# A two-layer backbone kernel: the steps of layer 0's pipeline are filled anew

## The edit

Diff, cut to its core; `turn_of` only renumbers the branch tiles. The new `wdt` and `mask16` are small tables, `posR` and the others take memory that is free then.

```diff
# start, DVE: positions for four tiles in one instruction; adding them moves behind the first block
+            for h in range(2):
+                e.tensor_tensor(pr[:, :, 0:256], freqB..., P("rowv", h*4, h*4+4)..., ALU.mult)   # 128x1024
+                ... tensor_scalar x2, scalar_tensor_tensor on 128x2048; ACT: one Sin per h
+            for tb in range(3):
+                if tb: positions(tb)          # 4 tiles, 8 adds
+                ... hT of block tb
+                for ct in range(2): gated(ct, tb)
# start, PE
-            transposes(0); transposes(1); transposes(2)
+            for tb in range(3):
+                transposes(tb)
+                for ct in range(2):
+                    branch_tile(ct, tb)
             for ct in range(8 + LAG):
-                    if ct < 8:
+                    if 2 <= ct < 8:
                         branch_tile(ct, tb)
-                if ct < 8: ada(*((0, ct + 4) if ct < 2 else (1, ct - 2)))
+                if ct >= 2: ada(*ADA[ct - 2])
+                if ct == 2: tables_dt()
+                elif ct == 4: tables_sums((0, 1)); tables_sums((2, 3, 4))
+                elif ct == 6: tables_rows()
# tables_sums, PE: three bf16 parts of dtA instead of float32; five masks
+                    for s in range(3):
+                        m = e.matmul(b[:, 0:384], mask16[SUMS[i]], dtS[s], start=(s == 0), stop=(s == 2))
# DVE makes the parts (split, 3 copies and 2 subtractions) after ct 3, acs and its parts after ct 4, wdd after 5;
# ACT: softplus after ct 2, three exps of 128x384 after ct 4, rows after ct 6
# start, POOL
             for i in range(4): load(i)
+            load(4); load(5); load(6)          # three branch tiles
+            e.wait_ge(*of("xT", 2, 7))
+            e.wait_ge(*of("xs", 11))
+            ... memset rawpad, the 18 krow loads, wdt   (the krow loads stood right behind load(3))
             e.wait_ge(*of("wtab"))
+            taps(0)
+            taps(1)
+            for ct in range(2, 10):
+                load(3 + 2 * ct)
+                if ct < 9: load(4 + 2 * ct)
+                for pair in range(4): round_pair((ct - 2) * 4 + pair)
+                if ct < 8: taps(ct)
# start, SP: after the loop that queues the x tiles (not changed)
+            e.wait_ge(*of("x", 9))
# rowD is stored in ct 7; cv3 loads wait for gD(1); rows_in(0) and rows_in(1) at n = -11

# fill and scan
+        def states_at(n):
+            a, st = n // 12 + 1, n % 12
+            if a < 4 and 9 <= st:
+                return [(a, k) for k in ((0,), (1,), (2, 3))[st - 9] if a >= 0]
+            if 1 <= a and st < 4 and a <= 4:
+                return [(a - 1, k) for k in (4 + 2 * st, 5 + 2 * st)]
+            return []
# chunk_front is cut in two; the fill stands between them
-                    b = ring((2, 3), "ex", g, d, i)
+                    b = bank(2 + "fb".index(d), "ex", g, d, i)
+            def chunk_carried(n):
-                b = ring((2, 3), "E", g, i)
+                b = ring((0, 1), "E", g, i)
-                e.wait_ge(*of("h_in", g, 11))
+                e.wait_ge(*of("h_in", g, 3 if blk == 0 else 11))
-                b = ring((2, 3), "ssq", g, blk)
+                b = ring((0, 1), "ssq", g, blk)
# PE's steps; ACT and DVE follow
+            for n in range(-13, 51):
+                if 0 <= n < 48: chunk_front(n)
+                  st 0: raw(a,0,1) raw(a,0,2)      st 1: raw(a,1,0) raw(a,1,1)   st 2: raw(a,1,2)
+                  st 3: conv4(a,0) conv4(a,1)      st 4: tokens(a,0) raw(a,2,0) raw(a,2,1)
+                  st 5: tokens(a,1) raw(a,2,2) raw(a,3,0)   st 6: raw(a,3,1) raw(a,3,2)
+                  st 7: conv4(a,2) conv4(a,3)
+                if 0 <= n < 48: chunk_carried(n)
+                chunk_y(n - 1); block_squares
+                if st == 8: tokens(a, 2)
+                for g, k in states_at(n): state(g, k)
+                if st in (8, 9, 10): gate_z(a, (0, 2, 1)[st - 8])
+                if a < 3 and st == 11: raw(a + 1, 0, 0)
# ACT, new: copies the states to bf16, once per direction (was POOL L1341)
+                        e.activation(h_in[g % 2][d][:, c, :], hs[d][s], AF.Copy)
# DVE, new: decays them ahead of its addition (was POOL L1343)
+                        e.tensor_tensor(v464(hs[d][s]), v464(hs[d][s]), Etab[:, c, 1, hsl]..., ALU.mult)
# POOL keeps end_weights (L1325) in states_at's steps; diagonals(a+1) moves from st 0 to st 9,
# the D diagonal to st 10, block_gate ahead of the loads
# SP: first_states at st 4, final_state at st 0; gate_b, lng, lnb and (POOL) wv[0] at n = 41, were 38 and 37

# out and v
-                    b = ring((6, 7), "v", c, vb)
+                    b = ring((3, 6, 7), "v", c, vb)
-                    out_tile(0, c, (0, 1, 2, 3))
+                    out_tile(0, c, (0, 1, 2))
```

More of the change, by code:

```diff
@@ L576, in tensor @@
                     block_squares((n - 5) // 12, (n - 5) % 12 // 4)
-                if a < 4:
-                    if st >= 8:
-                        for k in range(3):
-                            state(a, (st - 8) * 3 + k)
-                    if st == 11:
-                        gate_z(a, 1)
-                        gate_z(a, 2)
+                if 0 <= a < 4 and st == 8:
+                    tokens(a, 2)
+                for g, k in states_at(n):
+                    state(g, k)
+                if 0 <= a < 4 and st in (8, 9, 10):
+                    gate_z(a, (0, 2, 1)[st - 8])
+                if a < 3 and st == 11:
+                    raw(a + 1, 0, 0)
             def out_tile(L_, c, banks):
@@ L764, in chunk_front, with state @@
                 e.activation(Esb[n % 2], ps[bank_of[("E", g, i)]], AF.Exp).then_inc(*up("act_scan", "read", ("E", g, i)))
+            def state(g, k):
+                if k == 0 and g >= 2:
+                    e.wait_ge(*of("off", g - 2, 11))
+                for i, (d, o) in enumerate((("f", order2), ("b", order1))):
+                    s, c, first, last = o[k]
+                    if not (first and s < 2):
+                        e.wait_ge(*(of("h0", g, d) if first else of("h", g, d, k - 1)))
+                        e.activation(h_in[g % 2][d][:, c, :], hs[d][s], AF.Copy).then_inc(*up("act_scan", "h_in_" + d, g, k))
+                        C.at[("h_in", g, k)] = C.at[("h_in_" + d, g, k)]
             def block_squares(g, blk):
@@ L787, in scalar @@
             e.activation(stat[:, 0, :], stat[:, 0, :], AF.Exp, scale=-0.5).then_inc(*up("act_branch", "brstd"))
-            tables()
-            for n in range(-12, 51):
+            for n in range(-13, 51):
                 a, st = n // 12 + 1, n % 12
@@ new lines, in vector @@
+            for tb in range(3):
+                r = 0 if tb == 0 else 1
+                if tb:
+                    positions(tb)
+                for k in range(0, 8, 2):
+                    e.wait_ge(*of("xT", tb, k))
+                    e.tensor_scalar(hT[:, k, tb * 512:(tb + 1) * 512], ps[bank_of[("xT", tb, k)]], opsc[0][:, k, r:r + 1], modT[0][:, k, r:r + 1], ALU.mult, ALU.add).then_inc(*up("dve_setup", "read", ("xT", tb, k)))
+                    C.at[("hT", tb, k)] = C.at[("read", ("xT", tb, k))]
+                for ct in range(2):
+                    gated(ct, tb)
@@ L1046, in state @@
                     return
+                for i, (d, o) in enumerate((("f", order2), ("b", order1))):
+                    s, c, first, last = o[k]
+                    if not (first and s < 2):
+                        hsl = slice(16 * i + 4 * g, 16 * i + 4 * g + 4)
+                        e.wait_ge(*of("h_in_" + d, g, k))
+                        e.tensor_tensor(v464(hs[d][s]), v464(hs[d][s]), Etab[:, c, 1, hsl].unsqueeze(2).broadcast_to([128, 4, 64]), ALU.mult).then_inc(*up("dve_state", "dec", g, d, k))
                 e.wait_ge(*of("S", g, k))
@@ L1395, in gpsimd @@
                     load(29)
[L1396 to L1402 removed]
+                if st == 9 and a < 3:
+                    diagonals(a + 1)
+                elif st == 10 and 1 <= a < 3:
+                    diagonal_d(a + 1)
+                elif st == 5 and a == 1:
+                    e.wait_ge(*of("ub", 7))
+                    first_columns(1)
+                    diagonal_d(1)
             e.wait_ge(*of("yo", 3, 2, 1))
@@ L1456, in sync @@
                     e.dma_start(out=cD[ct - LAG].rearrange("q (c g) j -> (q c) g j", c=16), in_=cv2[(ct - LAG) % 2]).then_inc(*up("d_cD%d" % (ct % 2), "cD", ct - LAG, by=16))
-                if ct == 2:
+                if ct == 7:
+                    for q in range(3):
+                        e.wait_ge(*of("read", ("rowT", q)))
+                    e.dma_start(out=rowD.rearrange("g x t -> (g x) t"), in_=rowT[0:96, :]).then_inc(*up("d_rowD", "rowD", by=16))
+                if ct == 4:
                     e.wait_ge(*of("read", ("ada", 0, 5)))
```

560 lines of the change are left out of this document (292 added, 268 removed).

## The program it belongs to

```
h    = x * (1 + scale) + shift          # x_sample gets a sin/cos grid position first
proj = h @ w_in
# A: Mamba-2 SSD in 4 head groups, two directions, chunks of 128 tokens
xbc  = silu(depthwise_conv4(xbc));  dt = softplus(dt_raw + bias)
acs  = cumsum(dt * a_neg)               # per chunk
y_diag = (C B^T * exp(acs_i - acs_j)) @ (x*dt)
state  = h*exp(acs_end) + B^T @ (x*dt*exp(acs_end - acs))    # chain over chunks
y_off  = C @ h_in * exp(acs)
ya = rmsnorm((y_diag + y_off + D*x) * silu(z))
# B: Conformer branch
u  = val * sigmoid(glu);  u = depthwise_conv31(u)
yb = silu(layernorm(u)) * silu(gate)
x  = layernorm(ALPHA*x + gate * (concat(ya, yb) @ w_out))
```

## The kernel as it stood

| | us |
|---|---|
| median of 3 runs (1496.64 to 1565.82) | 1498.46 |
| the profiled execution, slowest core | 1495.91 |
| its span, core 1 (others 1473.8 to 1492.6) | 1494.2 |
| PE busy | 1052.9 (70%) |
| DVE busy | 651.0 (44%) |
| POOL busy | 555.1 (37%) |
| ACT busy | 430.5 (29%) |

### Its profile

One profiled execution on the slowest core, in us unless ns is written; L12 is line 12 of the kernel. 1 busy time (PEld: TensorE's weight loads), 2 busy tenths in 40 slices (PEclk: granted clock), 3 DMA queues, 4 the chain that ended last, 5 costly groups with the idle time before them and its releaser, 6 DMA issues.

```text
span 1494.2 us, 18985 instructions; the slowest of 8 cores (1473.8 to 1494.2 us)
## 1 busy us (share of the span) xinstructions
PE 1052.9 (70%) x5820; PEld 515.9 (35%) x5820; DVE 651.0 (44%) x1019; ACT 430.5 (29%) x709; POOL 555.1 (37%) x602
## 2 busy tenths in 40 slices
PE   0088898767518745674567455377788789999996
PEld 0053454445203322332233222133333344444442
DVE  1543333325442334233423346335444465555675
ACT  1131221223615422443244324303322331111122
POOL 3042645624393165316531554323212300000276
PEclk9999999886859866876687665589999999999998
DMA  9968577772511010101010107283220684342043
GB/s 182 284 107 129 105 146 135 149 184 60 129 49 38 8 31 16 37 8 30 16 38 8 44 9 146 49 215 128 84 85 29 132 187 63 43 52 34 23 147 127
DMA packets 103855, 130.19 MB, mean 87 GB/s; under 512 B 43112, under 2 KB 86504, under 8 KB 99664
## 3 DMA queue, kind: packets, MB, share of 16 engines
q0 software_dynamic: 36928, 48.21, 22.0%
q1 hardware_dynamic: 66832, 80.78, 17.3%
HBM read 141.79 MB, written 35.38 MB: 119 GB/s over the span
## 4 chain that ended last, share of the span: by engine, by line
PE 51%; DMA 11%; issue 10%; POOL 9%; DVE 8%; ACT 7%; SPq 2%; DVEq 0%; POOLq 0%; ACTq 0%
PE ps L648 11%; PE ps L595 10%; PE ps L412 6%; PE ps L355 5%; PE ps L615 4%; PE ps L445 3%; DMA arena<-xin 3%; DMA arena<-wbr 2%; POOL arena L1325 2%; DMA arena<-ltD 2%; POOL arena L1343 2%; ACT arena L760 2%; PE ps L426 2%; POOL arena L1247 1%; PE ps L379 1%
## 5 line engine op out<-in xcount | busy, mean ns | idle before, releaser
L595 PE MATMUL ps<-arena 128*128 128x512 bf16 x768 | 174.5, 387 | 18.1 <-DMA arena<-ltD 18.1
L648 PE MATMUL ps<-arena 128*128 128x512 bf16 x768 | 175.2, 381 | 3.5 <-DVE arena L1205 3.5
L1077 DVE SCALAR_TENSOR_TENSOR arena<-arena 128x512 bf16<-128x512 f32 x96 | 78.2, 855 | 157.4 <-ACT arena L760 156.5
L355 PE MATMUL ps<-arena 128*128 128x512 bf16 x576 | 133.9, 390 | 7.5 <-DMA arena<-wbr 7.5
L1414 POOL TENSOR_TENSOR arena<-arena 128x1024 f32<-128x1024 f32 x24 | 56.5, 2356 | 214.7 <-ACT arena L844 214.7
L615 PE MATMUL ps<-arena 128*128 128x512 bf16 x384 | 100.8, 421 | 34.3 <-ACT arena L859 34.2
L456 PE MATMUL ps<-arena 128*128 128x256 bf16 x88 | 25.7, 394 | 129.6 <-DVE arena L1057 90.8
L595 PEld LDWEIGHTS ps<-arena 128*128 128x128 bf16 x768 | 76.1, 99 | 114.7 <-issue 26.4
L412 PE MATMUL ps<-arena 128*128 128x512 bf16 x384 | 102.7, 428 | 3.5 <-ACT arena L712 2.4
L648 PEld LDWEIGHTS ps<-arena 128*128 128x128 bf16 x768 | 72.9, 98 | 84.7 <-issue 5.8
L950 DVE SCALAR_TENSOR_TENSOR arena<-arena,ps 128x256 bf16<-128x256 f32 (+1 forms) x32 | 57.5, 1889 | 99.5 <-ACT arena L688 99.5
(11 more groups left out here) (178 smaller groups left out, 1821.0 us busy)
## 6 DMA issues: line engine op xcount, KB each, us to landing
arena<-ada POOLq DMA_DIRECT2D x12, 1024.0 KB, 11.7
arena<-xin SPq DMA_DIRECT2D x16, 512.0 KB, 35.1
arena<-wout POOLq DMA_DIRECT2D x8, 1024.0 KB, 12.9
arena<-wug POOLq DMA_DIRECT2D x16, 512.0 KB, 5.7
cD<-arena SPq DMA_DIRECT2D x8, 784.0 KB, 5.2
arena<-cD SPq DMA_DIRECT2D x8, 784.0 KB, 5.7
arena<-wbr POOLq DMA_DIRECT2D x8, 768.0 KB, 15.9
arena<-ltD SPq DMA_DIRECT2D x12, 512.0 KB, 4.3
```

The costliest lines, as they stand in the source:

```text
L355: m = e.matmul(b, w[:, k, j * 128:(j + 1) * 128], hT[:, k, tb * 512:(tb + 1) * 512], start=(k == 0), stop=(k == 7))
L595: m = e.matmul(b, V[:, c, kt, :] if L_ else ltt[c % 3][:, kt, :], w[:, k, :], start=(kt == 0), stop=(kt == 15))
L648: m = e.matmul(b, w[:, k, (1 - j) * 128:(2 - j) * 128], hT[:, k, tb * 512:(tb + 1) * 512], start=(k == 0), stop=(k == 7))
L1077: e.scalar_tensor_tensor(MT[d][i % 2], L[di].rearrange("p (r i) -> p r i", r=4), 1.0, CBm[d][:, q * 128:(q + 1) * 128].unsqueeze(1).broadc ...
```

## A guess before measuring

The prediction took the order of work, with no engine full, to bound the scan. Its terms -8 -43 -113 +4 -22 sum to -182 us, giving 1316 us, range 1258 to 1395.

## On the chip

Change in run time: -7.4%.

The changed kernel takes **1385.9 us** (median; 1385.2 to 1438.1), the kernel before 1497.6 in the same comparison: ratio **0.926**, 95% interval 0.923 to 0.929. That is 111 us less. The forecast was 1316 us, 182 less, with a range of 1258 to 1395. The time is inside the range, at its slow end.

A forecast was written before the change was run, and what follows sets the result against it.

The forecast's parts named there:

- Transposes near 42: Sign of being right, in the start: PE's first long stretch of transposes begins near 42 us.
- first fill: From the branch's last sum to the scan's first step: 108 us instead of 150.7, -43 (-25 to -55).
- last group: Last group of the scan, now eight states without fill to cover them: +4 us (0 to +12).
- out and v: Output projection and v: a third bank shortens PE's stop before v's third piece, -22 us (-15 to -38).
- Start and branch: Start up to the branch's last sum: earlier transposes and POOL loads, less tables' cost, -8 us (-28 to +10).
- Groups: Groups 0 to 2 of the scan: 108 us each, -113 us in all (-62 to -152).
- decay on DVE: State decay in the scan, on DVE: taken as 0.45 us, between 0.35 and POOL's 0.61.
- tables: ACT's table switches in the scan: five a group instead of three, four more loads, 5.1 us, inside the steps.
- rival C: Scan: DVE and POOL hold each other up, 4.0 us lost in every one of 48 steps, 1509 us; chance 0.04.
- Steps 3 and 8: Scan steps of a group: step 3 at 9 us (conv4 7.1 plus exponents and E), step 8 at 7.9.
- the one engine full: POOL in the old kernel's steps 8 to 11, which hold all twelve states: busy 40.7 of 59.2 us.
- A: Rival for the scan: steps stay long, each step of two carrying a PE wait; 137 a group, about 1403; chance 0.15.

The follow-up runs named there:

- packed: Against the changed kernel, all twelve states of a group go back into steps 8 to 11, three a step: ratio 0.949, 34 us more.
- v_two: Changed kernel with the v projection back on two banks, 6 and 7, instead of three: ratio 0.946, 29 us more.
- start_both: Changed kernel with DVE adding next block's positions before gating, POOL issuing small loads once x landed and next weights between taps: 0.919, 11 us less.
- The two start kernels: start_both, and the same with x tiles 8 to 11 held until the first branch weights landed: 0.910, 24 us less than the changed kernel.
- fused: Changed kernel with one DVE instruction per head, with a PSUM operand, in place of a state's decay and addition: ratio 0.916, 15 us less, 1367 us.
- no_tables: Changed kernel with conv4's and the gates' silus run as Identity and Copy, so no table switches in the scan: ratio 0.913, 20 us less.
- dec_pool: Changed kernel with the states' copies and decays back on POOL, from ACT and DVE, in the same steps: ratio 0.926, no difference.
- sq_late: Changed kernel with ACT's squares of a gated block moved behind the next step's exponentials: ratio 0.929, no gain.
- order_states: Changed kernel with ACT and DVE taking the states ahead of the carried product and block's sum: ratio 0.929, no gain.
- fused_tok: The kernel of fused, with DVE copying step 8's tokens ahead of the carried product and block's sum: 1368.5 and 1370.9 us, ratio 0.915.
- ering: Changed kernel with exponents and E sharing banks 2 and 3 in one ring again: ratio 0.933, 10 us more.

## Review

### Why the prediction was right in direction and 70 us too low

- **Transposes near 42, first fill, last group, out and v: held.** PE's transposes stand at 41.2. The fill is 106.9 us (108 forecast), though it starts 25 us later than forecast; by packed 22 of its 44 us are the states that left it, and the tables' share was not measured. The last group costs 4.5 (4), and out and v gain 28 (22): v_two shows that v's third bank alone makes 29, 15 for the stops (19 forecast) and by difference 14 for matmuls that now run at full clock, which the sum left at nothing.
- **Start and branch: the step that failed was to take the first weights as there.** The forecast let PE go from the transposes straight into two branch tiles, that is with their weights there at 47 and 54. They came at 56.7 and 69.5, issued at 24.7 and 32.7 among four ada blocks and twelve x tiles on the same DMA engines. With start_both's order, holding four x tiles back shortened the first wait (the weights land at 53.5) and removed the second. Then the additions of positions, which I had placed at 61 to 66 behind the gating, came behind a late gating at 79 to 84, and again for block 2. The wait for uD that the forecast named as a sign of being wrong came too, 7.8 us. POOL's chain of 33 us of small loads and taps was pushed along. So the term was +17 for -8, outside its ends. The two start kernels show that order and transfers, not the new work, made most of it: with both mended the same branch ends at 287.
- **Groups: 125 a group for 108, at the end of the range given.** Of the 17 us, 1.7 are the sum of the steps (109.7, taken as 108). Three sub-terms were too small. (1) The **decay on DVE**, 0.45 taken, 0.93 measured. I had the mechanism as rival C, with 4 us a step, and gave nearly the quiet price to the sum; the truth is in between. fused gives back 15 us in all, 13 of them in the three groups. (2) The **tables**: I put four more loads, 5.1 us, "inside the steps above", but step 3 was summed as conv4 and products, 9 us, with none in it, and step 8 likewise. By no_tables the ten loads of a group cost 5 us of its time on the slowest core, 15 in three groups; the share of the four new ones no run separates. (3) **Steps 3 and 8**: I gave step 3 only what PE does in it, and nothing for its two states, whose chain comes behind conv4's silus and a table load and stops PE for 4.8 us; and I gave step 8 nothing for DVE's masks, carried product and block's sum ahead of the token copies, for which PE stops 4.7 us. Both are only partly cured by (1) and (2): fused leaves step 3 at 15.1, no_tables step 8 at 12.4.
- **The wait of E for the exponentials is gone, as forecast,** but what the earlier trace rows showed as 23.2 us of idle time a group is worth 10 us in all.
- **That POOL, "the one engine full" in the states' steps, was what held them, fell.** dec_pool has copies and decays on POOL and takes the same time, with shorter groups. Of the parts that were taken back, the states' place gained most: packed costs 34 us. POOL's load per group came out near the 45 us that I gave (47.9, 49.8, 43.6), and it did not matter: with 66.8 a group in dec_pool (200.3 in three) the groups were shorter.
- **Clock:** 0.82 to 0.83 in the groups, where I had named above 0.85 as the sign of short stops; before it was 0.74 to 0.76. By this sign the stops are shorter than they were and longer than forecast, which is what the time says too.
- **Rivals.** A (steps stay long, 137 a group, 1403) was nearest in time, and its condition (each step of two states carries a wait, with matmuls at a lower clock behind it) is what the rows show; its price was 12 us a group too high. C's mechanism is real at a fraction of its price: if every decay beyond 412 ns were lost on the path, that were 54 x (0.93 - 0.41) = 28 us in three groups, and fused recovered about half.
- **Signs.** Of the signs that the forecast named for being wrong these came: a wait for uD in iteration 2 (7.8 us), steps 3 and 5 above 12 us (7 and 9 stayed near 9), decays at 0.93, a stop before C B of 4.8.

**What stays open.** After fused and no_tables some 8 of the 17 us a group are not accounted for on the slowest core (if the two add, which wasn't run). PE's longest waits left are those for the third tokens (38.0 us in three groups); that the 8 lie there is not shown. Three changes of order (sq_late, order_states, fused_tok) moved that wait (33.0, 45.4, and 31.8 against 37.2 in fused) and gained nothing. Whether less work on DVE or ACT in steps 3, 5 and 8 would, or another place of the tokens, was not tried.

### What to carry to other kernels

Price an operation that is moved to another engine by the company it will have there, not by its quiet row: here two SBUF operands on DVE beside a busy POOL doubled it in the mean, and with one operand in PSUM it did not change. Where a step was full of chained waits, taking away one wait on a bank returned less than half of it (ering) and three swaps of order nothing, while shortening an operation inside the chain (fused) and spreading the chains over more steps (packed, undone) did pay. Read the stretches too when a total does not move: in dec_pool two effects cancelled. And when PE is made to start earlier, check that its first weights can be there: order the loads by first use, since a queue filled "all at once" delays exactly the one that is needed next.

### What the runs showed of the hardware

- A DVE instruction with two SBUF operands took 412 to 2986 ns for the same 256 columns beside POOL; the addition of the same shape with one operand in PSUM took 406 to 423 ns in all 54, and the fused form of 64 columns with a PSUM operand 267 to 283 ns in all 216.
- The stretching moves with the work: with decays on POOL (median 612 ns there) the masks on DVE rose from 762 to 1022 ns in the mean, and a pair of masks that started with POOL's gate took 3.17 us instead of 1.29.
- PE's lower clock came behind the longer stop only: in the v tiles the 8 matmuls behind a stop of 1.86 us took 1.91 us at a granted clock of 1.00, and the 16 behind one of 3.62 us took 5.32 us, 333 ns each, at 0.68.
- Ten table loads of 1.28 us a group cost 4 to 8 us of its time, depending on the core, so a third or more of their 12.8 us lay beside other waits. The instruction behind a load started 0.01 us after its end (595.40 + 1.28, next at 596.69).
